# GpSimd instead of VectorE splits the 16 pieces of the output projection's weights

## The chip, the cores and the metric

The kernel runs on one core of a Trainium2 chip. The metric is the time of one execution on the device in microseconds (us). Engines are named as in the profile: PE is TensorE's matrix multiplier, DVE is VectorE, ACT is ScalarE, POOL is GpSimd, SP is SyncE, which here only issues DMAs.

## What is computed

The reference is one layer of a streaming encoder over 1024 prompt tokens and 64 sample tokens that see a cache of 2048 keys. All values are float32. Cut to what matters here:

```
n  = rms_norm(x, norm_attn_g)
q, k, v of 4 differential heads and of 8 stick-breaking heads = n @ w_in
differential:   a = softmax(q1 k1) - lam * softmax(q2 k2);  o = rms_norm(a @ v)
stick-breaking: z = q k / 8;  log_keep = log_sigmoid(-z)
                a = exp(log_sigmoid(z) + sum of log_keep over the later keys);  o = a @ v
h  = x + concat(o_diff, o_stick) @ w_out
y  = rms_norm(h + swiglu(h))
```

`w_out` is 1024 x 1024. The kernel multiplies float32 numbers in three passes: each factor is split into a rounded high part and the low rest, and high x high, high x low and low x high are added up. So every weight has to be split before use: high = round(w), low = w - high.

## The kernel before, in words

The program has four stages that follow each other on all engines: the input projection, attention (`attend`), the output projection with the norm behind it (`mix`), and the feed-forward layer (`feed`). The change lies in `attend`.

`attend` walks through 40 steps, 5 for each of 8 units; a unit is two heads. Steps 0 to 19 are differential attention, steps 20 to 39 stick-breaking. Four steps of a unit hold two blocks of 128 prompt rows each, and one holds the 64 sample rows of both heads. Every engine runs its own loop over iterations i and meets the others at semaphores only. In iteration i of the stick-breaking half PE turns the weights of step i (`turn`, transposes on line 1776), multiplies them with the values (lines 1802 to 1809), makes the scores of step i+3 (lines 1743 to 1760) and transposes two pieces of keys of the next unit (line 1722). ACT turns the scores into sigmoids (lines 1431, 1436), copies the turned weights out of PSUM (line 1445) and the high parts of keys and queries (lines 1397, 1399). DVE runs the products along the keys of step i+1 as scans (`survive`, line 1619: both inputs, the sigmoids `z` and a mask `near` or `far`, lie in SBUF), takes the low parts of keys (line 1524, one input in PSUM) and of queries (lines 1531, 1534), subtracts shifted values (`shift`, lines 1631, 1634), and splits pieces of `w_out`: `split_w_out` rounds a piece of 128 x 512 into `wo_hi` (line 1642, a CAST in the profile), `low_w_out` subtracts it into `wo_lo` (line 1649).

The order on DVE is the order of the code in its loop: scans and preparations of the iteration, then the shifts, then the pieces of `w_out` of that iteration. A table says which pieces go where:

```python
    for k, i in enumerate((21, 22, 24, 26, 27, 29, 31, 32, 33, 33, 34, 34, 35, 35, 36, 36)):
        wout_at.setdefault(i, []).append(k)
```

So pieces 0 to 7 are split one by one in iterations 21 to 32, and pieces 8 to 15 in pairs in iterations 33 to 36. Piece 8 (`EARLY`) also waits until PE has made all scores of units 0 to 6, since the upper half of `wo_hi` and `wo_lo` lies where keys of an earlier unit were.

Pieces come in through a ring of six slots in `staging`, which they share with keys, queries and shifted values. SP issues these loads in the same order; a slot is loaded again when its old content has been used up, and for a piece of `w_out` that is the count `wo_lo_done`. Two others wait for all 16 low parts: DVE itself before the first head norm of `mix` (line 903), and PE before its first product with `w_out` (line 2153). POOL makes small tables and masks early in `attend`, ending with `make_masks` before step 20, and then has nothing to do until `norm_heads_pool` at the start of `mix`.

Of the kernel before, what the change touches and what calls it, by code (L numbers as in the profile page):

```python
# [25 lines left out]
F32 = mybir.dt.float32  # L26
F32R = mybir.dt.float32r
ALU = mybir.AluOpType
# [8 lines left out]
BANK = 512  # L37
# [28 lines left out]
def rstd_pool(nc, pool, ms, sumsq, rstd, neg_half, width, done, count):  # L66

    nc.gpsimd.tensor_scalar(ms, sumsq, 1.0 / width, EPS, ALU.mult, ALU.add).then_inc(done, 1)
    pool.wait_ge(done, 2 * count + 1)
    nc.gpsimd.tensor_tensor(rstd, ms, neg_half, ALU.pow).then_inc(done, 1)  # L70
# [850 lines left out]
def norm_heads_pool(nc, pool, t, i):  # L921
    NT = t["seq"] // P + 1
    n = P if i < NT - 1 else t["dec"]
    NH = t["mixed1"].shape[1] // P
    pool.wait_ge(t["combined"], 5 * i + 2)
    rstd_pool(nc, pool, t["head_ms"][0:n, i % 2], t["head_sq"][0:n, i % 2], t["head_rstd"][0:n, i % 2],
              t["neg_half"][0:n, 0:NH], P, t["head_rstd_done"], i)


def attend(nc, t):  # L930
# [6 lines left out]
    NU, ND, SPU = 8, 4, 5  # L937
# [15 lines left out]
    EARLY = t["w_out"].shape[0] // P  # L953
# [7 lines left out]
    def is_sample(x):  # L961
        return x % SPU == sample_place(x)
# [40 lines left out]
    seg0, grp0, wt0, ready0 = [0], [0], [0], [0]  # L1003
# [13 lines left out]
    for x in range(NSTEP):  # L1017
        for g in range(len(groups(x))):
# [3 lines left out]
            else:  # L1022
                y, j = owner[grp0[x] + g + LAG] if grp0[x] + g + LAG < len(owner) else (NSTEP, grp0[x] + g + LAG - len(owner))
# [7 lines left out]
    prep_at, shift_at, wout_at = {}, {}, {}  # L1031
# [13 lines left out]
    KD = t["w_out"].shape[0] // P  # L1045
# [9 lines left out]
    raw_of, raw_list = {}, []  # L1055
# [28 lines left out]
    def slot_of(e):  # L1084

        return t["raw_order"][e % RAW]
# [20 lines left out]
    raw_landed = []  # L1107
# [4 lines left out]
    with ExitStack() as ctx:  # L1112
# [6 lines left out]
        def sem(name):  # L1119
            return ctx.enter_context(nc.semaphore(name))  # L1120
# [10 lines left out]
        raw = t["staging"][:].rearrange("p (s i n) -> p s i n", s=RAW, n=P)  # L1131
# [13 lines left out]
        raw_loaded = t["raw_loaded"]  # L1145
# [3 lines left out]
        wo_hi_done = sem("wo_hi_done")  # L1149
        wo_lo_done = sem("wo_lo_done")  # L1150
# [12 lines left out]
        scored = sem("scored")  # L1163
# [160 lines left out]
        @block.gpsimd  # L1324
        def _(pool):
            pool.wait_ge(*t["factors_split"])
            nc.gpsimd.memset(lowest[:], 0.0).then_inc(tables, 1)
            nc.gpsimd.iota(near[:], [[-1, seq]], base=seq - P, channel_multiplier=1,
                           allow_small_or_imprecise_dtypes=True).then_inc(tables, 1)
            pool.wait_ge(tables, 2)  # L1330
            last, behind = near[:, seq - P:], far[:, 0:P]
            nc.gpsimd.memset(behind, 1.0).then_inc(near_done, 1)
            pool.wait_ge(near_done, 1)
            nc.gpsimd.affine_select(out=behind, in_=behind, compare_op=ALU.is_gt, fill=-1.0, base=0,
                                    pattern=[[-1, P]], channel_multiplier=1).then_inc(near_done, 1)
            pool.wait_ge(near_done, 2)
            nc.gpsimd.tensor_tensor(last, last, behind, ALU.mult).then_inc(near_done, 1)
            pool.wait_ge(near_done, 3)
            nc.gpsimd.memset(near[0:CHUNK, seq - CHUNK:], MASKED).then_inc(near_done, 1)
            for k, a in enumerate(HALVES):  # L1340
                pool.wait_ge(tables, k + 2)
                nc.gpsimd.iota(far[a:a + CHUNK], [[-1, LIVE]], base=past, channel_multiplier=1,
                               allow_small_or_imprecise_dtypes=True).then_inc(tables, 1)

            pool.wait_ge(*t["sample_summed"])
            for q in qS_hi + qS_lo:
                for a in HALVES:
                    off = q[a:a + CHUNK, CHUNK - a:P - a].bitcast(mybir.dt.uint32)
                    nc.gpsimd.memset(off, 0).then_inc(zeroed, 1)
            pool.wait_ge(zeroed, 10)  # L1350

            def scale_lowest(x):
                pool.wait_ge(tables, 4)
                pool.wait_ge(biased, seg0[x + 1])
                nc.gpsimd.tensor_scalar(lowest[:, x % 4], lowest[:, x % 4], SLOPES[x // SPU], 0.0, ALU.mult,
                                        ALU.add).then_inc(lowest_scaled, 1)

            def make_masks():

                pool.wait_ge(biased, seg0[SB0])  # L1360
                pool.wait_ge(tables, 4)
                nc.gpsimd.memset(near[:], 0.0).then_inc(stripes, 1)
                pool.wait_ge(stripes, 1)
                nc.gpsimd.affine_select(out=near[:, seq - P:], in_=near[:, seq - P:], compare_op=ALU.is_gt, fill=1.0,
                                        base=0, pattern=[[-1, P]], channel_multiplier=1).then_inc(masks, 1)
                pool.wait_ge(masks, 1)
                nc.gpsimd.memset(far[:], 0.0).then_inc(stripes, 1)
                pool.wait_ge(stripes, 2)
                for k, a in enumerate(HALVES):
                    pool.wait_ge(masks, k + 1)  # L1370
                    nc.gpsimd.affine_select(out=far[a:a + CHUNK, past:], in_=far[a:a + CHUNK, past:],
                                            compare_op=ALU.is_gt, fill=1.0, base=0, pattern=[[-1, CHUNK]],
                                            channel_multiplier=1).then_inc(masks, 1)
                pool.wait_ge(masks, 3)

            for x in range(SB0):
                scale_lowest(x)
            make_masks()
            norm_heads_pool(nc, pool, t, 0)

        @block.scalar
# [132 lines left out]
        def _(dve):  # L1514
# [118 lines left out]
                    cur = v[u % 2][0:rows, place]  # L1633
                    nc.vector.tensor_tensor(cur, raw[0:rows, slot_of(e), 0], cur, ALU.subtract).then_inc(shifted, 1)

            def split_w_out(n):
                k, j = divmod(n, 2)
                e = raw_of["wout", n]
                if n == EARLY:
                    dve.wait_ge(scored, seg0[SPU * (NU - 1)])  # L1640
                dve.wait_ge(raw_loaded[slot_of(e)], raw_landed[e])
                nc.vector.tensor_copy(t["wo_hi"][k][:, j * BANK:(j + 1) * BANK],
                                      raw[:, slot_of(e)].rearrange("p a b -> p (a b)")).then_inc(wo_hi_done, 1)

            def low_w_out(n):
                k, j = divmod(n, 2)
                part = (slice(None), slice(j * BANK, (j + 1) * BANK))
                dve.wait_ge(wo_hi_done, n + 1)
                nc.vector.tensor_tensor(t["wo_lo"][k][part], raw[:, slot_of(raw_of["wout", n])].rearrange("p a b -> p (a b)"),
                                        t["wo_hi"][k][part].bitcast(F32), ALU.subtract).then_inc(wo_lo_done, 1)  # L1650

            def negative_lambda():

                dve.wait_ge(lam_act, 1)
                nc.vector.tensor_tensor(lam[:, 4:5], lam[:, 3:4], lam[:, 2:3], ALU.subtract).then_inc(lam_dve, 1)
                dve.wait_ge(lam_dve, 3)
                nc.vector.tensor_scalar(lam[:, 5:6], lam[:, 4:5], -LAM_INIT, None, ALU.add).then_inc(lam_dve, 1)
                dve.wait_ge(lam_dve, 4)
                nc.vector.tensor_copy(lam_rows[CHUNK:], lam[CHUNK:, 5:6]).then_inc(lam_dve, 1)
# [5 lines left out]
            for i in iterations:  # L1665
                if i == -1:
                    negative_lambda()
                    dve.wait_ge(lam_dve, 5)
                if i == 0:
                    far_distances()  # L1670
                if SB0 <= i + 1 < NSTEP:
                    survive(i + 1, 0)
                for s, slots in enumerate(SLICES):
                    if 0 <= i + JOIN < SB0 and s < (1 if is_sample(i + JOIN) else 2):
                        combine(i + JOIN, s)
                    for j in slots:
                        if 0 <= i + SCORE < SB0 and j < len(units(i + SCORE)):
                            read_scores(i + SCORE, j)
                        if SB0 <= i + 1 < NSTEP and j + 1 < ready0[i + 2] - ready0[i + 1]:
                            survive(i + 1, j + 1)  # L1680
                    for piece in pieces_of(i, s):
                        prepare(piece)
                for piece in shift_at.get(i, ()):
                    shift(piece)
                for n in wout_at.get(i, ()):
                    split_w_out(n)
                for n in wout_at.get(i, ()):
                    low_w_out(n)

            dve.wait_ge(wo_lo_done, 2 * KD)  # L1690
            norm_heads_dve(nc, dve, t, 0, "first")
# [1556 lines left out]
```

## Time and profile before

| what | value |
|---|---|
| median of three runs | 1408.41 us (1406.29 to 1408.46) |
| the profiled execution | 1405.33 us, of it span 1403.5 us |
| PE busy | 1357.6 us, 97% of the span |
| DVE busy | 998.1 us, 71% |
| ACT busy | 620.5 us, 44% |
| POOL busy | 453.8 us, 32% |
| stick-breaking half of `attend`, from step 20's first weights to PE's first product with `w_out` | about 434 to 576 us |

The span is the time from the first to the last instruction; 1.8 us lie around it. Busy time is an average over stages with different limits, so the stage in question is read by itself. In the timeline a row gives start, duration, engine, line, operation, output<-inputs, shapes and count, and in brackets the idle time before it with what ended it. Rows that follow each other without a gap are merged, and durations overlap by some 0.08 us, so the price of an instruction in a full queue is read from start to start.

### The profile page before, as it was taken

To read this page: it belongs to the slowest core of one execution; us is meant where nothing else is said; L and a number is where in the kernel's file an instruction comes from. 1 tells how busy PE (TensorE), PEld (TensorE's weight loads), DVE (VectorE), ACT (ScalarE), POOL (GpSimd) and SP (SyncE) were. 2 spreads that over 40 slices of the span, in tenths; PEclk is the share of its full clock that TensorE was granted. 3 is DMA by queue.
4 is the path that set the end of the run, shared out by engine and by line. 5 is a ranking of instruction groups with operands and counts; after the bars stand their busy time and mean duration, and the time that the engine had idled before them with its cause. 6 is when DMAs were issued, how large, how long until landed. Compare 5 with 4: busy or idle time off the path is not lost.

```text
span 1403.5 us, 23797 instructions
## 1 busy us (share of the span) xinstructions
PE 1357.6 (97%) x9152; PEld 1194.3 (85%) x9152; DVE 998.1 (71%) x1317; ACT 620.5 (44%) x1112; POOL 453.8 (32%) x416
## 2 busy tenths in 40 slices
PE   6999999989999999999799999999999999999997
PEld 5778888768888787788689999999999998788886
DVE  5896858698868999766686766565766666753466
ACT  6634333278887877333342132232132233533343
POOL 2133331200010000111274454454454454644354
PEclk9999999999999999999999999999999999999999
DMA  7265542465444555433134443444443448855554
GB/s 250 76 213 187 204 160 74 145 174 142 129 128 116 143 140 144 149 136 108 54 121 154 165 156 109 145 145 153 167 154 110 147 173 288 298 175 165 164 181 172
DMA packets 172200, 218.05 MB, mean 155 GB/s; under 512 B 19836, under 2 KB 110328, under 8 KB 170680
## 3 DMA queue, kind: packets, MB, share of 16 engines
q1 hardware_dynamic: 163416, 193.13, 42.5%
q0 software_dynamic: 3840, 12.58, 2.8%
q10 hardware_dynamic: 4832, 10.82, 2.1%
q8 instruction: 74, 1.21, 0.4%
q14 instruction: 38, 0.31, 0.1%
HBM read 152.98 MB, written 63.50 MB: 154 GB/s over the span
## 4 chain that ended last, share of the span: by engine, by line
PE 47%; DVE 1%; DMA 1%; issue 1%; ACT 0%; SPq 0%; POOL 0%; ACTq 0%; DVEq 0%
PE ps_feed L2997 11%; PE ps_feed L2998 11%; PE ps_feed L2999 11%; PE ps_feed L3028 4%; PE ps_feed L3027 4%; PE ps_feed L3026 4%; PE ps_feed L3042 1%; PE ps_feed L3043 1%; DMA aux<-in_w_down 1%; DMA aux<-t_dram 0%; DVE parts_early L2865 0%; DVE shared L2865 0%; DVE blocks L2843 0%; DVE blocks L2844 0%; DVE blocks L2910 0%
## 5 line engine op out<-in xcount | busy, mean ns | idle before, releaser
L792 PE MATMUL ps_proj<-shared 128*128 128x512 f32 x224 | 90.1, 402 | 2.1 <-DVE shared L546 1.2
L2678 ACT COPY aux<-ps_feed 128x544 f32<-128x544 f32 x22 | 13.5, 615 | 170.3 <-PE ps_feed L2999 170.3
L1445 ACT COPY aT<-ps_aT 128x512 f32<-128x512 f32 (+2 forms) x168 | 81.4, 528 | 16.7 <-PE ps_aT L1776 16.2
L793 PE MATMUL ps_proj<-shared 128*128 128x512 f32 x224 | 88.3, 394 | 0.0
L794 PE MATMUL ps_proj<-shared 128*128 128x512 f32 x224 | 88.1, 393 | 0.0
L2628 POOL TENSOR_TENSOR ring_more<-staging,ring_more 128x512 fp32r<-128x512 f32 x45 | 69.6, 1550 | 56.5 <-ACT ring_more L2664 56.3
L2628 POOL TENSOR_TENSOR shared<-staging,shared 128x512 fp32r<-128x512 f32 x41 | 60.0, 1468 | 83.4 <-ACT shared L2664 83.4
L1776 PE MATMUL ps_aT<-ident,z 128*128 128x128 f32 (+1 forms) x568 | 82.7, 279 | 3.4 <-DVE z L1619 2.1
L2892 DVE TENSOR_TENSOR blocks<-ps_feed,blocks 128x512 f32<-128x512 f32 x56 | 36.0, 682 | 66.2 <-PE ps_feed L3028 66.2
L1619 DVE TENSOR_TENSOR_SCAN z<-z,near 128x1024 f32<-128x1024 f32 (+7 forms) x64 | 81.4, 1334 | 0.0
L2997 PE MATMUL ps_feed<-shared,ring_more 128*128 128x272 f32 x264 | 76.6, 290 | 1.8 <-issue 1.8
L2997 PE MATMUL ps_feed<-parts_early,shared 128*128 128x272 f32 x256 | 74.5, 291 | 2.7 <-PEq L3184 2.7
L2999 PE MATMUL ps_feed<-shared,ring_more 128*128 128x272 f32 x264 | 76.2, 289 | 0.0
L1776 PEld LDWEIGHTS ps_aT<-ident,z 128*128 128x128 f32 (+1 forms) x568 | 63.3, 141 | 15.1 <-issue 7.4
L2998 PE MATMUL ps_feed<-shared 128*128 128x272 f32 x264 | 76.1, 288 | 0.0
L2998 PE MATMUL ps_feed<-parts_early,ring_more 128*128 128x272 f32 x264 | 76.1, 288 | 0.0
L2999 PE MATMUL ps_feed<-shared 128*128 128x272 f32 x264 | 76.1, 288 | 0.0
L2998 PE MATMUL ps_feed<-shared,ring_more 128*128 128x272 f32 x264 | 76.1, 288 | 0.0
L2999 PE MATMUL ps_feed<-parts_early,ring_more 128*128 128x272 f32 x264 | 76.0, 288 | 0.0
L2997 PE MATMUL ps_feed<-parts_early,ring_more 128*128 128x272 f32 x264 | 76.0, 288 | 0.0
L2997 PE MATMUL ps_feed<-shared 128*128 128x272 f32 x264 | 75.6, 286 | 0.0
L2998 PE MATMUL ps_feed<-parts_early,shared 128*128 128x272 f32 x256 | 74.6, 291 | 0.0
(372 smaller groups left out, 4520.3 us busy)
## 6 DMA issues: line engine op xcount, KB each, us to landing
staging<-s_dram SPq DMA_DIRECT2D x50, 256.0 KB, 4.4
staging<-in_w_gate SPq DMA_DIRECT2D x11, 1024.0 KB, 7.8
blocks<-in_w_up SPq DMA_DIRECT2D x11, 1024.0 KB, 5.4
blocks<-in_w_down SPq DMA_DIRECT2D x11, 1024.0 KB, 9.8
t_dram<-blocks SPq DMA_DIRECT2D x11, 1024.0 KB, 3.9
s_dram<-blocks SPq DMA_DIRECT2D x11, 1024.0 KB, 5.2
w_raw<-in_w_in SPq DMA_DIRECT2D x10, 1024.0 KB, 6.6
staging<-in_cache_sb_v POOLq DMA_DIRECT2D x31, 256.0 KB, 3.2
```

Of the source, the lines that this page charges most:

```text
L792: nc.tensor.matmul(res, a_hi[:, k, cols], b_hi[:, k], start=start, stop=False)
L793: nc.tensor.matmul(res, a_hi[:, k, cols], b_lo[:, k], start=False, stop=False)
L794: return nc.tensor.matmul(res, a_lo[:, k, cols], b_hi[:, k], start=False, stop=(k == HK - 1))
L1445: last = nc.scalar.copy(aT[:, G % AT, 0:f], ps_aT[:, G % 2, 0:f])
L1619: nc.vector.tensor_tensor_scan(back, back, mask[:, ::-1], 1.0, ALU.mult, ALU.max).then_inc(ready, 1)
L1776: last = nc.tensor.transpose(ps_aT[0:m, G % 2, k], z(x, at, m), t["ident"][:, :])
L2628: nc.gpsimd.tensor_tensor(w_lo, product_source(m)[0], w_hi.bitcast(F32), ALU.subtract).then_inc(w_lo_done, 1)
L2997: nc.tensor.matmul(res, w_hi[:, k], x_hi, start=(k == 0), stop=False)
L2998: nc.tensor.matmul(res, w_hi[:, k], x_lo, start=False, stop=False)
L2999: last = nc.tensor.matmul(res, w_lo[:, k], x_hi, start=False, stop=(k == HK - 1))
L3026: nc.tensor.matmul(res, a_hi[:, rows], b_hi, start=(k == 0), stop=False)
L3027: nc.tensor.matmul(res, a_hi[:, rows], b_lo, start=False, stop=False)
```

## The change

DVE loses `split_w_out` and `low_w_out` and the two loops that call them. POOL gets one function that does both for a piece, and calls it for all 16 pieces in a row, between `make_masks` and `norm_heads_pool`. The waits are the same: the piece has landed, the high part is written, and for piece 8 the scores. The table `wout_at` still sets the order of the loads on SP.

```diff
             make_masks()
+            for n in range(2 * KD):
+                split_w_out(n)
             norm_heads_pool(nc, pool, t, 0)
```
```diff
+            def split_w_out(n):
+                k, j = divmod(n, 2)
+                e = raw_of["wout", n]
+                part = (slice(None), slice(j * BANK, (j + 1) * BANK))
+                piece = raw[:, slot_of(e)].rearrange("p a b -> p (a b)")
+                if n == EARLY:
+                    pool.wait_ge(scored, seg0[SPU * (NU - 1)])
+                pool.wait_ge(raw_loaded[slot_of(e)], raw_landed[e])
+                nc.gpsimd.tensor_copy(t["wo_hi"][k][part], piece).then_inc(wo_hi_done, 1)
+                pool.wait_ge(wo_hi_done, n + 1)
+                nc.gpsimd.tensor_tensor(t["wo_lo"][k][part], piece, t["wo_hi"][k][part].bitcast(F32),
+                                        ALU.subtract).then_inc(wo_lo_done, 1)
```
```diff
-                for n in wout_at.get(i, ()):
-                    split_w_out(n)
-                for n in wout_at.get(i, ()):
-                    low_w_out(n)
 
             dve.wait_ge(wo_lo_done, 2 * KD)
```

On DVE, iterations 33 and 34 of the kernel before, from the last piece of keys to the scans of step 36 (in these lists the scan is written as SCALAR_TENSOR_TENSOR on `z` and `near`, the weights as `shared`):

```order
595 L1524 TENSOR_TENSOR kT_lo<-ps_z,kT_hi 128x512
596 L1631 TENSOR_TENSOR v<-staging,v 128x512
597 L1642 CAST shared<-staging 128x512 x2
598 L1649 TENSOR_TENSOR shared<-staging,shared 128x512 x2
599 L1619 SCALAR_TENSOR_TENSOR z<-z,near 128x1024 x2
600 L1619 SCALAR_TENSOR_TENSOR z<-z,near 128x128 x2
601 L1631 TENSOR_TENSOR v<-staging,v 128x512
602 L1642 CAST shared<-staging 128x512 x2
603 L1649 TENSOR_TENSOR shared<-staging,shared 128x512 x2
604 L1619 SCALAR_TENSOR_TENSOR z<-z,near 128x640 x2
```

The same stretch of DVE in the changed kernel (its lines stand 15 further down):

```order
579 L1539 TENSOR_TENSOR kT_lo<-ps_z,kT_hi 128x512
580 L1646 TENSOR_TENSOR v<-staging,v 128x512
581 L1634 SCALAR_TENSOR_TENSOR z<-z,near 128x1024 x2
582 L1634 SCALAR_TENSOR_TENSOR z<-z,near 128x128 x2
583 L1646 TENSOR_TENSOR v<-staging,v 128x512
584 L1634 SCALAR_TENSOR_TENSOR z<-z,near 128x640 x2
```

The four instructions of each pair of pieces are gone, and the scans follow the shifted values directly.

On POOL, the end of the masks and the first head norm in the kernel before:

```order
109 L1367 MEMSET far 128x2112
110 L1371 AFFINE_SELECT far<-far 64x64 x2
111 L68 TENSOR_SCALAR head_stats<-head_stats 128x4
112 L70 TENSOR_TENSOR head_stats<-head_stats,neg_half 128x4
113 L1942 UNCONDITIONAL_BRANCH
```

The last piece and the first head norm in the changed kernel (thirty more such rows stand between the masks and these):

```order
141 L1384 CAST shared<-staging 128x512
142 L1386 TENSOR_TENSOR shared<-staging,shared 128x512
143 L68 TENSOR_SCALAR head_stats<-head_stats 128x4
144 L70 TENSOR_TENSOR head_stats<-head_stats,neg_half 128x4
145 L1937 UNCONDITIONAL_BRANCH
```

A copy and a subtraction for each of 16 pieces now stand on POOL ahead of the first head norm.

## Rows read from the trace of the kernel before

**Rows 1.** Busy time by stretch: us, PE, PEld, DVE, ACT, POOL, PEclk, DMA, GB/s

```profile
448.00:523.00 75.00, 73.17 (x822) 60.16 (x822) 68.87 (x75) 58.88 (x129) 0.00 (x0) 1.00 0.55 152
523.00:572.00 49.00, 46.06 (x549) 37.56 (x549) 48.10 (x53) 33.95 (x72) 0.00 (x0) 1.00 0.46 127
```

**Rows 2.** Waits of PE, 411 to 572 us: total us, times, longest

```profile
PE ps_aT L1776 <- DVE z L1619: 2.1, 4, 0.9
...
PE ps_aT L1776 <- ACT aT L1445: 1.1, 4, 0.4
...
PE ps_z L1756 <- DVE shared L1524: 0.6, 1, 0.6
PE ps_z L1756 <- DVE kT_lo L1524: 0.5, 1, 0.5
```

**Rows 3.** Timeline of DVE, the end of the stage

```profile
531.78 0.42 DVE L1642 CAST shared<-staging 128x512 fp32r<-128x512 f32 x1
...
532.85 5.09 DVE L1619 TENSOR_TENSOR_SCAN z<-z,near 128x768 f32<-128x768 f32 x4
537.86 0.66 DVE L1524 TENSOR_TENSOR kT_lo<-ps_z,kT_hi 128x512 fp32r<-128x512 f32 x1
...
539.04 0.76 DVE L1642 CAST shared<-staging 128x512 fp32r<-128x512 f32 x2
...
540.91 5.10 DVE L1619 TENSOR_TENSOR_SCAN z<-z,near 128x1024 f32<-128x1024 f32 x4
...
561.79 10.09 DVE L1619 TENSOR_TENSOR_SCAN z<-z,near 128x896 f32<-128x896 f32 x8
```

**Rows 4.** Timeline of PE behind the last scan, and of ACT ahead of 537.86

```profile
572.26 1.09 PE L1776 MATMUL ps_aT<-ident,z 128*128 128x128 f32 x8
...
575.92 0.50 PE L2153 MATMUL ps_feed<-shared,mT_hi 128*128 128x512 f32 x1
...
535.60 0.58 ACT L1397 CAST kT_hi<-ps_z 128x512 fp32r<-128x512 f32 x1
```

**Rows 5.** Timeline of POOL and DVE around 410 us, and POOL's idle time behind

```profile
410.13 1.58 DVE L1602 SCALAR_TENSOR_TENSOR z<-z,ratio 128x768 f32<-128x768 f32 x2
...
409.36 0.96 POOL L1362 MEMSET near<- 128x1024 f32 x1
410.46 0.83 POOL L1364 TENSOR_SCALAR_AFFINE_SELECT near<-near 128x128 f32<-128x128 f32 x1
...
573.33 0.20 POOL L68 TENSOR_SCALAR head_stats<-head_stats 128x4 f32<-128x4 f32 x1 [159.35 <-DVE head_stats L905]
...
1.23 0.29 POOL L3144 TENSOR_SCALAR_AFFINE_SELECT ident<-ident 128x128 f32<-128x128 f32 x1 [0.25 <-POOL neg_half L3142]
```

**Rows 6.** Timeline of DVE and POOL in `feed`, where both subtract

```profile
699.70 2.43 DVE L2761 TENSOR_TENSOR shared<-blocks,shared 128x2176 fp32r<-128x2176 f32 x1 [1.67 <-ACT shared L2672]
...
745.25 0.69 DVE L2843 TENSOR_TENSOR blocks<-blocks 128x512 f32<-128x512 f32 x1
745.86 1.78 DVE L2844 TENSOR_TENSOR blocks<-blocks 128x512 f32<-128x512 f32 x1
...
757.74 0.71 DVE L2813 TENSOR_TENSOR blocks<-ps_feed,blocks 128x544 f32<-128x544 f32 x1
...
700.26 3.02 POOL L2628 TENSOR_TENSOR ring_more<-staging,ring_more 128x512 fp32r<-128x512 f32 x1 [1.08 <-ACT ring_more L2664]
...
757.24 1.29 POOL L2628 TENSOR_TENSOR shared<-staging,shared 128x512 fp32r<-128x512 f32 x1 [0.37 <-ACT shared L2664]
```

**Rows 7.** SP's issues of pieces 8 to 11, and issue to landing of all

```profile
533.63 0.91 SPq L1211 DMA_DIRECT2D staging<-in_w_out x2
...
536.08 0.98 SPq L1211 DMA_DIRECT2D staging<-in_w_out x2
...
DMA to landing us min/median/max: 3.2/3.5/4.8
```

**Rows 8.** Timeline of DVE and PE earlier in the stage

```profile
470.71 0.69 DVE L1524 TENSOR_TENSOR shared<-ps_z,shared 128x512 fp32r<-128x512 f32 x1 [1.95 <-ACT shared L1397]
...
479.45 4.54 DVE L1619 TENSOR_TENSOR_SCAN z<-z,far 128x2112 f32<-128x2112 f32 x1
...
484.87 1.04 PE L1776 MATMUL ps_aT<-ident,z 128*128 128x128 f32 x8
```

More of the change, by code:

```diff
@@ L1634, in shift @@
                     nc.vector.tensor_tensor(cur, raw[0:rows, slot_of(e), 0], cur, ALU.subtract).then_inc(shifted, 1)
[L1636 to L1650, printed above, removed]
             def negative_lambda():
```

## The prediction

> **What bounds the kernel now.** I read the page's chain of waits first: it is PE nearly all the way, so only what makes PE wait can change the time. Then the busy times of the stage that the change touches [rows 1]. From 448 to 523 us PE is busy 73.2 of 75 us and DVE 68.9; from 523 to 572 us PE falls to 46.1 of 49 and DVE rises to 48.1. So there are two parts: first PE sets the pace and DVE has a little room, and at the end DVE has none. POOL does nothing in either.
>
> The waits of PE say the same [rows 2]. Over the whole stage it waits 2.1 us for scans, in four waits that the timeline puts into the last part, 1.1 us for ACT's copies of the turned weights, which follow the scans, and once each 0.6 and 0.5 us for a low part of keys. That is 4.3 us, and no speed of DVE can give back more than that.
>
> The timeline of DVE shows the end [rows 3]. From 537.86 us DVE has no gap until the last scan ends at 561.79 + 10.09 = 571.88. PE turns the weights of this scan from 572.26 on, and its first product with w_out starts at 575.92, with no idle time between [rows 4]. So whatever DVE gains or loses up to 571.88 moves PE's end of the stage, gains only up to PE's own waits, losses almost in full. Everything behind the stage just shifts.
>
> **What is removed from DVE.** From 539.04 to 540.91 a pair of pieces costs 1.87 us from start to start [rows 3]. There are four pairs in this stretch: 7.5 us. Piece 7 ahead of it costs 532.85 - 531.78 = 1.07 us. With it gone DVE would come to the last keys (now 537.86) at 536.8, and ACT has their high part ready at 535.60 + 0.58 = 536.2 [rows 4], so this gain is kept. Without any new cost the last scan would end 8.55 us sooner, at 563.3.
>
> The seven pieces ahead of that (0 to 6), at about 1.07 us each, lie where DVE regularly runs into a wait for ACT, such as the 1.95 us at 470.71 [rows 8]; ACT there waits for PE. Their removal only makes such waits longer. What it can give is PE's two waits for low parts of keys, 0.6 + 0.5 us [rows 2]; since GpSimd may take part of it back I count half, -0.6 us.
>
> **What is added on POOL.** 16 copies and 16 subtractions, in 159 us in which POOL has no work [rows 5]. Only the first head norm is queued behind them. By itself that would be free. But POOL and DVE don't run freely beside each other. In feed both subtract 128x512 tiles out of SBUF [rows 6]: DVE takes 0.69 us alone at 745.25 and 1.78 us for the next one, during a subtraction of POOL. At 700.26 POOL's subtraction takes 3.02 us instead of 1.29 while DVE is in a long one of 2.43 us. The two take turns, each for a whole instruction. A DVE operation with one input in PSUM isn't held: 0.71 us at 757.74, in the middle of a POOL subtraction. So a POOL subtraction costs DVE 1.78 - 0.69, some 1.10 us, if DVE stands at an operation with both inputs in SBUF. A scan reads z and a mask, both in SBUF, and DVE's time in this stretch is nearly all scans. No row shows a scan beside a POOL operation; I take the turn-taking from the subtractions.
>
> The copy has no row on POOL. From above it is bounded by the subtraction (1.29 us long, 1.10 held), from below by filling: 0.96 us for 128x1024 [rows 5], half of it 0.48, of which I count 0.45 as held. I take 0.6 us, nearer to the filling, since a copy has one input stream, as filling has one output stream. That a POOL operation with one input also takes turns is seen at 410.46: 0.83 us beside a DVE operation on two SBUF inputs, 0.29 for the same operation on a tile of the same size elsewhere [rows 5]. The copy is not below zero, since it adds nothing that could free DVE.
>
> The Trainium skill (GPSIMD Engine Reference, Engine selection) calls one-input operations on GpSimd "roughly line-rate"; at its 1.2 GHz an estimate is 512 / 1.2 = 0.43 us, and the sum below would be 2.1 instead of 3.4. No row here shows it.
>
> **How many of them collide.** Pieces 8 to 11 are issued from 533.63 and 536.08 on and land 3.5 us later, the first at 537.1 [rows 7]. From there each POOL operation waits for the running scan and then holds up the next one, so a piece takes two scans (1.27 us each on average: the twelve of the two last rows take 5.10 + 10.09 us [rows 3]) and its own 1.7 us, about 4.2 us. Eight pieces run from 537.1 to about 571. All of this lies inside DVE's busy stretch, so all 16 collide, but for the first copy, which starts beside the keys (one input in PSUM) and holds only the other half. The later four pieces need slots that pieces 8, 9, 10 and a shifted value free; each load takes under 4.8 us against POOL's 4.2 per piece and three pieces of lead, so they don't come late.
>
> DVE therefore loses 8 x 1.10 + 8 x 0.6 - 0.3 = 13.3 us and saves 8.55: its last scan ends 4.75 us later, at 576.6. Behind the last scan PE has a little to win back: it now starts 0.4 us after the scan, and half of the eight transposes at 572.26 (0.5 us) don't need it; I count 0.7. POOL is done five us before DVE, so the waits for all 16 low parts end nothing. **Sum: 4.75 - 0.7 - 0.6 = +3.4 us.** The profiled execution of 1405.33 us would become 1408.7; the median of the runs stands 3.1 above that execution, and gives 1411.8.
>
> With the copy at 0.45 the sum is +2.2, with 1.10 it is +7.4. The sign turns at a copy of 0.18 us.
>
> **The rivals.**
>
> Scans aren't held (faster). A scan of 2112 elements takes 4.54 us [rows 8], a subtraction of 2176 takes 2.43 [rows 6], about half, so the path to SBUF may stand open half the time, and POOL could run beside it. For it: no row has the two together. Against it: every subtraction in rows 6 with two SBUF inputs is held for whole instructions, the long one too. Then DVE's last scan ends near 563.3 and PE gains what it waits, at most 4.3 us and more likely 3.5: 1404.9.
>
> The Trainium skill (SBUF — State Buffer, "SBUF: two separate sides") calls the pair of ports an exclusive lock between a GpSimd operation that reads SBUF and a DVE operation "with two SBUF inputs", held for the whole instruction. By that rule this rival falls and the sum stays at +3.4. The trace agrees for subtractions (1.78 against 0.69 us); no row shows a scan.
>
> The earlier pieces cost too (slower still). Between 448 and 531 us DVE is ahead of PE by little: the sample scan that ends at 479.45 + 4.54 = 483.99 is needed at 484.87 [rows 8], 0.9 us later. A piece on POOL costs DVE 1.7 us where it saved 1.07. If pieces fall on such scans and the next wait for ACT doesn't take it up, each costs 0.6 us and more; for the eight (0 to 7) that adds some 4 us: 1415.8. It decides only if pieces land just ahead of the sample scans.
>
> Half the collisions miss. If DVE wins the turn more often, or POOL does several pieces while DVE is at keys, the 13.3 us fall to about 8 and the sum to 8 - 8.55 - 0.7 - 0.6 = -1.9: 1406.5.
>
> **How the numbers follow.** A measurement can tell about 0.2%, 2.8 us, from no change. Forecast 0.60, of it slower 0.40 (a copy above about 0.52 us) and within 0.2% 0.20; its own range is 1410.0 to 1415.8. Scans not held 0.20, of it faster 0.12 and within 0.08. Earlier pieces cost too 0.12, slower. Half miss 0.08, of it within 0.06, and 0.01 on either side. Together: faster 0.13, same 0.34, slower 0.53. The range goes from 1405.5 to 1417.0: it leaves out the better part of the first rival and the worst of the second, under 2 in 10.
>
> **What would show it.** Right: scans behind 537 us stretched by about 1.1 and 0.6 us in turn, POOL's subtractions above 1.29 us, the last scan ending near 576 us after the same start, and PE waiting for scans by some 7 us instead of 2.1. Wrong: scans of unchanged length, with PE's waits on them gone; or a POOL copy far from 0.6 us. If PE's waits grow already before 531 us, the second rival holds.

## The result

The change makes the kernel slower by about 5 us: 1412.47 us (median of 7 runs, 1410.52 to 1415.74) against 1407.49 (7 runs, 1404.47 to 1408.51), a ratio of 1.0037 with a 95% interval of 1.0024 to 1.005. The profiled execution of the kernel after took 1410.52 us with a span of 1408.7, that of the kernel before 1405.33 with 1403.5. So the forecast of 1411.8 has the right side and two thirds of the size: +3.4 us forecast, some +5 measured. It gets there on a road that the kernel doesn't take: the last scan ends 3.0 us earlier than before, not 4.75 later.

The busy times by stretch of the kernel after (us, PE, PEld, DVE, ACT, POOL, PEclk, DMA, GB/s) answer to [rows 1]; the later rows are new, and one row of the kernel before for the same 4 us follows them.

```profile
448.00:523.00 75.00, 74.28 (x836) 61.23 (x834) 68.72 (x65) 59.73 (x131) 14.90 (x12) 1.00 0.54 152
523.00:572.00 49.00, 45.97 (x555) 37.71 (x555) 44.62 (x31) 34.10 (x73) 36.11 (x15) 1.00 0.38 110
...
576.00:580.00 4.00, 1.66 (x7) 1.25 (x8) 3.50 (x7) 1.21 (x4) 1.59 (x2) 0.70 0.81 225
580.00:584.00 4.00, 4.00 (x10) 2.97 (x10) 1.65 (x3) 0.00 (x0) 1.59 (x2) 0.50 0.24 93
```

```profile
580.00:584.00 4.00, 4.00 (x21) 3.28 (x20) 2.58 (x4) 1.16 (x3) 0.00 (x0) 1.00 0.54 154
```

Up to 523 us PE is now busy 1.1 us more: the two waits for low parts of keys [rows 2] are gone. Up to 572 nothing is lost. The loss lies behind: from 576 to 580 PE does little, and from 580 to 584 its granted clock is 0.50, the lower of its two levels (1.2 GHz), at which it runs 10 matmuls where the kernel before ran 21.

What DVE and POOL do at the end of the stage, DVE first (timeline; start, duration), answers to [rows 3]:

```profile
535.19 0.67 DVE L1539 TENSOR_TENSOR kT_lo<-ps_z,kT_hi 128x512 fp32r<-128x512 f32 x1
...
536.41 7.96 DVE L1634 TENSOR_TENSOR_SCAN z<-z,near 128x1024 f32<-128x1024 f32 x4
544.29 1.72 DVE L1646 TENSOR_TENSOR v<-staging,v 128x512 f32<-128x512 f32 x1
545.93 7.95 DVE L1634 TENSOR_TENSOR_SCAN z<-z,near 128x640 f32<-128x640 f32 x4
553.80 0.62 DVE L1649 TENSOR_TENSOR v<-staging,v 64x128 f32<-64x128 f32 x1
554.35 4.54 DVE L1634 TENSOR_TENSOR_SCAN z<-z,far 128x2112 f32<-128x2112 f32 x1
558.82 10.06 DVE L1634 TENSOR_TENSOR_SCAN z<-z,near 128x896 f32<-128x896 f32 x8
575.76 0.69 DVE L903 TENSOR_TENSOR staging<-staging 128x512 f32<-128x512 f32 x1 [6.88 <-DMA staging<-mixedT]
```

```profile
540.26 3.14 POOL L1386 TENSOR_TENSOR shared<-staging,shared 128x512 fp32r<-128x512 f32 x1
543.35 0.74 POOL L1384 CAST shared<-staging 128x512 fp32r<-128x512 f32 x1
...
552.74 1.54 POOL L1384 CAST shared<-staging 128x512 fp32r<-128x512 f32 x1
554.36 15.59 POOL L1386 TENSOR_TENSOR shared<-staging,shared 128x512 fp32r<-128x512 f32 x1
569.90 0.61 POOL L1384 CAST shared<-staging 128x512 fp32r<-128x512 f32 x1
570.59 1.28 POOL L1386 TENSOR_TENSOR shared<-staging,shared 128x512 fp32r<-128x512 f32 x1
...
572.50 1.27 POOL L1386 TENSOR_TENSOR shared<-staging,shared 128x512 fp32r<-128x512 f32 x1
```

In steps 35 and 36 the two engines take turns as forecast: four scans of 5.10 us now take 7.96. Then the turns stop. Piece 13's subtraction is asked for at 554.36, 0.01 us after the sample scan has begun, and GpSimd gets nothing until the last of nine scans ends at 558.82 + 10.06 = 568.88. These nine have the lengths that they had before (4.54 and 10.06 us). VectorE is done early; pieces 13 to 15 are late, the last at 573.77. No other copy or subtraction of GpSimd in this trace takes more than 3.5 us.

What hangs on these pieces shows in the issues of SP, in ACT and in PE:

```profile
571.95 0.32 SPq L880 DMA_DIRECT2D staging<-mixed  x1
...
575.69 0.62 ACT L1962 CAST mT_hi<-staging 128x512 fp32r<-128x512 f32 x1 [3.43 <-DMA staging<-mixedT]
576.22 0.37 ACT L1460 COPY aT<-ps_aT 128x256 f32<-128x256 f32 x1
```

```profile
572.91 1.09 PE L1804 MATMUL ps_o<-aT,v 128*64 128x128 f32 x16
576.64 0.44 PE L1804 MATMUL ps_o<-aT,v 128*64 128x128 f32 x4 [2.63 <-ACT aT L1460]
578.78 0.77 PE L2148 MATMUL ps_feed<-shared,mT_hi 128*128 128x512 f32 x1 [1.71 <-DVE mT_lo L2024]
579.35 0.63 PE L2149 MATMUL ps_feed<-shared,mT_hi 128*128 128x512 f32 x1
...
584.04 0.79 PE L2129 MATMUL ps_feed<-ident,staging 128*128 128x128 f32 x4
```

The next stage reads its first tile `mixed` into a slot of the ring in which a late piece lies, so the load is issued at 571.95, just behind piece 14's subtraction. With the load of the same tile's `mixedT` that follows it at once, it has landed at 575.7. ACT's first step on it stands in ACT's order ahead of the last copy of turned weights (576.22), for which PE waits 2.63 us; then PE waits 1.71 us more for the low part that VectorE makes of the same tile. In the kernel before the same load and the same places of PE were these:

```profile
565.31 0.32 SPq L880 DMA_DIRECT2D staging<-mixed  x1
```

```profile
574.68 1.31 PE L1809 MATMUL ps_o<-aT,v 128*64 128x128 f32 x20
575.92 0.50 PE L2153 MATMUL ps_feed<-shared,mT_hi 128*128 128x512 f32 x1
...
578.83 0.60 PE L2134 MATMUL ps_feed<-ident,staging 128*128 128x128 f32 x4
```

That closes the sum. PE reaches its last batch of values 574.68 - 572.91 = 1.77 us sooner (0.27 of it from ahead of the first scan of this half). From there to the first product it takes 5.87 us instead of 1.24, a loss of 4.63. From the first product to the next transposes it takes 5.26 us instead of 2.91, a loss of 2.35, since its clock is at the lower level (0.63 us a product instead of 0.40). -1.77 + 4.63 + 2.35 = +5.21 us, and the two profiled executions differ by 5.19.

### The profile page after: what moved, and what is told of

It reads as the page before. It is cut to its first block, busy times and chain, and to the rows that moved or that the text cites. A ratio compares the mean times of both kernels' runs of the same rounds, so it can differ in the third digit from the quotient of the medians.

```text
span 1408.7 us, 23797 instructions
## 1 busy us (share of the span) xinstructions
PE 1360.1 (97%) x9152; PEld 1195.9 (85%) x9152; DVE 996.2 (71%) x1285; ACT 620.5 (44%) x1112; POOL 509.6 (36%) x448
## 4 chain that ended last, share of the span: by engine, by line
PE 47%; DMA 1%; DVE 1%; issue 1%; SPq 0%; ACT 0%; POOL 0%; ACTq 0%; DVEq 0%
PE ps_feed L2992 11%; PE ps_feed L2993 11%; PE ps_feed L2994 11%; PE ps_feed L3023 4%; PE ps_feed L3022 4%; PE ps_feed L3021 4%; PE ps_feed L3037 1%; PE ps_feed L3038 1%; DMA aux<-in_w_down 1%; DMA aux<-t_dram 0%; DVE parts_early L2860 0%; DVE blocks L2838 0%; DVE blocks L2839 0%; POOL shared L2628 0%; DVE blocks L2905 0%
## 5 line engine op out<-in xcount | busy, mean ns | idle before, releaser
L1634 DVE TENSOR_TENSOR_SCAN z<-z,near 128x1024 f32<-128x1024 f32 (+7 forms) x64 | 90.5, 1476 | 0.0
```

The source lines that it names most:

```text
L1634: nc.vector.tensor_tensor_scan(back, back, mask[:, ::-1], 1.0, ALU.mult, ALU.max).then_inc(ready, 1)
```

## The experiments

The two theories at the start. **A**: the late pieces are to blame, which GpSimd can't finish beside the last nine scans, and what waits for them (the load, ACT, PE, the clock). **B**: the turns themselves cost it, by what they take from VectorE.

**Pieces 12 to 15 in other slots of the ring.** Two empty entries stand ahead of piece 12, so that the slots of the first tile of `mixed` come free early.

```
             for piece in table.get(i, ()):
+                if (kind, piece) == ("wout", 12):
+                    raw_list += [("skip", None)] * 2
                 raw_of[kind, piece] = len(raw_list)
...
```

The lines that pass over the empty entries are left out here.

> The changed kernel, with the last four pieces moved on by two places in the ring, so that the two slots into which the first head norm's input is loaded no longer hold the two pieces that GpSimd finishes last. Theory A (the loss comes from loads that wait for GpSimd's late pieces): the first load of mixed is issued near 565 us instead of 572, PE's 2.6 and 1.7 us waits ahead of its first product with w_out go, no half clock follows them, and the time ends 1 to 2 us below the kernel before. Theory B (the loss comes from scans that GpSimd makes longer): the time stays 4 to 5 us above the kernel before.

Measured: 1409.56 us (11 runs), 1.0020 [1.0011, 1.0029] of the kernel before, against 1.0037 for the kernel after. That lies between the two theories: 2.7 us above the kernel before, where A had 1 to 2 below and B 4 to 5 above. The load is issued at 565.01, as before the change, and still PE waits. VectorE's and PE's rows:

```profile
574.11 0.69 DVE L903 TENSOR_TENSOR staging<-staging 128x512 f32<-128x512 f32 x1 [4.93 <-POOL shared L1397]
...
577.13 0.47 PE L2159 MATMUL ps_feed<-shared,mT_hi 128*128 128x512 f32 x1 [2.61 <-DVE mT_lo L2035]
```

The wait for the slot explains about 2.4 us (0.0017 of 1407). When it goes, a second wait on the same late pieces takes its place, which theory A hadn't reckoned with: VectorE waits for all 16 low parts before its first step of the next stage. PE idles 2.61 us instead of 4.34, and the half clock is shorter. The subtraction of piece 13 took 15.59 us here too.

**Only pieces 0 to 7 on GpSimd, and only pieces 8 to 15.** The others are split on VectorE as in the kernel before. Shown is GpSimd's loop against the kernel after; VectorE's loops, which come back for the others, are left out.

```
-            for n in range(2 * KD):
+            for n in range(0, 8):
                 split_w_out(n)
```

```
-            for n in range(2 * KD):
+            for n in range(8, 16):
                 split_w_out(n)
```

> Pieces 0 to 7 on GpSimd, pieces 8 to 15 on VectorE as in the kernel before. Theory A: nothing is late at the end; PE's two waits for low parts of keys go, 1 to 1.5 us below the kernel before. Theory B, and the second rival of the prediction (the earlier pieces cost too): 0 to 4 us above it.

> Pieces 0 to 7 on VectorE as before, pieces 8 to 15 on GpSimd. Theory A: the whole loss is here, 5 to 7 us above the kernel before, with the last GpSimd subtractions held up during the last scans and the same waits of PE. Theory B: 3 to 5 us above it, with a last scan that ends later than before.

Measured: pieces 0 to 7 on GpSimd 1404.92 us (11 runs), 0.9986 [0.9977, 0.9996]: 1.9 us faster than the kernel before. Pieces 8 to 15 on GpSimd 1413.87 (4 runs), 1.005 [1.0037, 1.0064]: 7.0 slower. The halves add up to 5.1, what the whole change costs. The early half is a gain: PE is busy 74.36 of the 75 us up to 523, and the two waits for keys are gone. In the late half one operation of POOL is held again, this time a copy, that of piece 14:

```profile
560.28 15.06 POOL L1386 CAST shared<-staging 128x512 fp32r<-128x512 f32 x1
```

It is asked for 0.12 us before that kernel's sample scan begins (560.40), and it too runs only when the last scan has ended (574.94). So it is neither the piece nor the kind of operation.

**The kernel after once more**, without a change.

> The changed kernel once more, to see whether the long hold of one GpSimd subtraction (15.6 us in the first trace, behind twelve VectorE scans without a gap) comes again. If it follows from the order of the work, it comes again at the same piece with 14 to 16 us. If it is chance, the subtraction gets its turn behind the first scan, as earlier ones did, and VectorE's last scan ends 3 to 5 us later.

Measured: 1411.39 us (one run); the subtraction of piece 13 takes 15.59 us again and PE waits 3.02 and 1.71 us. It is no accident of one execution.

**Pieces 0 to 11 on GpSimd, 12 to 15 on VectorE.** This keeps the turns of step 35 and half of those of step 36 and takes away what is asked for beside the last nine scans. Again only GpSimd's loop is shown.

```
-            for n in range(2 * KD):
+            for n in range(0, 12):
                 split_w_out(n)
```

> Pieces 0 to 11 on GpSimd, 12 to 15 on VectorE as in the kernel before. Against the run with pieces 0 to 7 on GpSimd (1404.92, last scan ending at 571.52) VectorE loses two pairs, 2 x 1.88 = 3.8 us, and its operations are held by four subtractions and four copies, 4 x (1.10 + 0.37) = 5.9 us at most. Theory A (the collisions cost that, and the kernel after is slow by its last four pieces alone): the last scan ends 1 to 2 us later, at 572.5 to 573.5, no operation of GpSimd takes over 4 us, the load of the next stage's first tile is issued before 568, TensorE has no wait over 1.5 us and no half clock, and the time is 1405.5 to 1407. If the first four of the late pieces are what is dear: 1408 or more.

Measured: 1406.49 us (12 runs), 1.0001 [0.999, 1.0012]. The turns of pieces 8 to 11 are all there; the scans of step 35 take the same 7.95 us (VectorE's timeline):

```profile
536.48 7.95 DVE L1636 TENSOR_TENSOR_SCAN z<-z,near 128x1024 f32<-128x1024 f32 x4
544.35 1.71 DVE L1648 TENSOR_TENSOR v<-staging,v 128x512 f32<-128x512 f32 x1
545.98 6.54 DVE L1636 TENSOR_TENSOR_SCAN z<-z,near 128x640 f32<-128x640 f32 x4
...
560.83 10.08 DVE L1636 TENSOR_TENSOR_SCAN z<-z,near 128x896 f32<-128x896 f32 x8
```

Against the run with pieces 0 to 7, VectorE loses 2.86 + 1.05 + 1.45 = 5.4 us to turns and saves two pairs, 3.75: 1.6 us. The medians differ by 1.57, though their intervals overlap a little. One part of the expectation missed: the last scan ends at 570.91, not 572.5 to 573.5. The profiled execution with pieces 0 to 7 was the late one: its first scan of this half starts at 426.68 us against 424.44 here, and from 283 to 301 us, long before, its granted clock is 0.62 against 0.81. So the lengths, not the places, are to be compared: from the last keys to the end of the last scan 35.65 us against 34.01, 1.6 more. Another missed as well: TensorE has a wait of 1.9 us for a scan between 555 and 560, and its clock stands at 0.72 from 560 to 566. VectorE sets the end there, and the time didn't suffer.

So the turns cost 1.6 us for four pieces, and moving the last four pieces too costs 0.0036 of 1407, 5.0 us. Theory A holds for the size; B is right in kind and pays a third as much for as many pieces.

**Why is GpSimd shut out?** Six runs ask. In the first, piece 13's subtraction isn't asked for until the sample scan has ended; in the next two, 4 and 20 empty fillings on GpSimd delay it by 0.6 and 3.2 us (the diff shows the one with 4).

```
                 pool.wait_ge(wo_hi_done, n + 1)
+                if n == 13:
+                    pool.wait_ge(ready, ready0[37] + 1)
```

```
+                if n == 13:
+                    for d in range(4):
+                        nc.gpsimd.memset(lowest[:, d % 4], 0.0).then_inc(stripes, 1)
+                        pool.wait_ge(stripes, 3 + d)
```

> The kernel after; GpSimd's subtraction of piece 13 (the one that took 15.59 us in the kernel after) is not asked for until VectorE's sample scan of 4.54 us, the first of the nine back to back, has ended. Theory A (GpSimd gets its turn behind any scan if it hasn't waited as long as that one of 4.54 us): the subtraction gets its turn behind the first or second scan of the eight that follow and takes 1.3 to 3.5 us; the scans behind 559 us are stretched by about 1.1 and 0.4 us in turn, the last scan ends near 572 to 573 us instead of 568.9, the three last pieces are done by 570 instead of 573.8, the load of the next stage's first tile is issued by 568 instead of 571.95, and the kernel comes out 1 to 4 us faster than the kernel after. Theory B (these eight scans let nothing in, whatever the wait before): the subtraction begins near 559, is held until the last scan ends near 569, the scans keep their lengths, and the time is that of the kernel after, 1410 to 1413.

> The kernel after, with four empty fillings of 0.12 us each on GpSimd ahead of piece 13's subtraction, so that it is asked for some 0.5 us later, clearly behind the start of the sample scan instead of in the same 0.01 us. Theory A1 (it is only the coincidence with the scan's start that shuts GpSimd out): it gets its turn when the sample scan ends, takes 4 to 5.5 us, and the scan behind it is stretched by 1.1 us. Theory A2 (a wait of more than some 3 us is what shuts it out): still held to the end of the nine scans, some 15 us. Theory B (the eight last scans let nothing in): the same 15 us.

> The kernel after, with twenty empty fillings of 0.12 us each on GpSimd ahead of piece 13's subtraction, so that it is asked for some 2.5 to 3 us later, in the second half of the sample scan of 4.54 us. Theory A1 (coincidence) and A2 (the long wait): it waits about 2 us for the scan's end, as other operations of GpSimd do, gets its turn and takes 3 to 4 us; the next scan is stretched by 1.1 us. Theory B (the eight last scans let nothing in): some 13 us, to the end of the nine scans.

Measured: 1413.07 us (4 runs), 1.0049 [1.0035, 1.0062], and 1412.0 and 1413.91 for the delays (one run each). POOL's row of the first:

```profile
559.92 10.92 POOL L1388 TENSOR_TENSOR shared<-staging,shared 128x512 fp32r<-128x512 f32 x1 [4.75 <-DVE z L1636]
```

With the two delays the subtraction is asked for at 556.07 and 559.83 and takes 14.94 and 12.34 us. In all three it runs only when the last scan has ended. Neither the coincidence with the scan's start nor a wait that has grown too long is the cause: a request made 0.22 us into the first scan of step 38 (559.70) isn't served at any of the next seven borders between scans. Theory A of the first run and A1 and A2 of the third, by which it would have been served, are refuted. The twenty fillings, which read nothing, ran at 0.11 us each beside the sample scan, which kept its 4.54 us.

In two more runs VectorE has a short instruction ahead of each scan of step 38, first a filling of one column, then an addition of one column.

```
+                if x == 38:
+                    nc.vector.memset(inv_sum[:, j, 0, 0:1], 0.0).then_inc(inverted, 1)
                 dve.wait_ge(kept, segs - seg0[SB0])
```

```
+                if x == 38:
+                    nc.vector.tensor_tensor(inv_sum[:, j, 0, 0:1], row_sum[:, j, 0, 0:1], row_sum[:, j, 0, 0:1],
+                                        ALU.add).then_inc(inverted, 1)
```

> The kernel after, with a one-column filling on VectorE (no input, 0.1 us or less) ahead of each of the four scans of step 38, so that the sample scan and these scans no longer follow each other directly. Theory C (GpSimd is shut out only where one scan follows another in this stretch; an instruction between them that reads nothing in SBUF lets it in): piece 13's subtraction gets its turn behind the sample scan and takes 4 to 8 us instead of 15.59, the four scans of step 38 are stretched by 1.1 and 0.4 us in turn. Theory D (VectorE keeps GpSimd out of these nine scans whatever stands between): still some 15 to 16 us.

> The same with a one-column addition of two SBUF inputs on VectorE (some 0.1 us) ahead of each of the four scans of step 38 instead of the filling. Theory C1 (only an instruction without SBUF inputs opens the door): the subtraction takes 15 to 16 us as in the kernel after, although the run with the filling lets it in. Theory C2 (any other instruction between two scans): 4 to 8 us here too. Theory D: 15 to 16 us in both runs.

Measured: 1411.99 and 1411.64 us (one run each); POOL's rows, first with the filling, then with the addition:

```profile
555.80 15.71 POOL L1386 TENSOR_TENSOR shared<-staging,shared 128x512 fp32r<-128x512 f32 x1
```

```profile
554.68 15.87 POOL L1386 TENSOR_TENSOR shared<-staging,shared 128x512 fp32r<-128x512 f32 x1
```

A short instruction between the scans (0.06 and 0.12 us in the trace) doesn't open them. In the last run of this group, piece 7's subtraction is held back until the first scan of step 33, whose four scans have the shapes of step 38.

```
+                if n == 7:
+                    pool.wait_ge(ready, ready0[33] + 1)
```

> The kernel after; GpSimd's subtraction of piece 7 (521.31 us, beside VectorE's keys) is not asked for until the first scan of step 33 has ended. The four scans of step 33 have the same shapes as those of step 38 (896, 896, 256, 256), but lie in the middle of the stage, with keys (one input in PSUM) behind them. Theory E (scans of these shapes let nothing in): the subtraction is asked for near 525 us, is held until the keys behind the fourth scan begin near 527.7, and takes some 4 us; the scans of 256 stay at 0.66 us. Theory F (it is the end of the stage that shuts GpSimd out, where nothing but scans is left): it gets its turn behind the second scan near 526.6, takes about 3 us, and the first scan of 256 is stretched from 0.66 to 1.7 us.

Measured: 1410.67 us (one run). POOL's row, then VectorE's:

```profile
524.64 2.85 POOL L1388 TENSOR_TENSOR shared<-staging,shared 128x512 fp32r<-128x512 f32 x1 [2.83 <-DVE z L1636]
```

```profile
524.41 2.00 DVE L1636 TENSOR_TENSOR_SCAN z<-z,near 128x896 f32<-128x896 f32 x1
526.32 1.70 DVE L1636 TENSOR_TENSOR_SCAN z<-z,near 128x256 f32<-128x256 f32 x1
527.95 0.66 DVE L1636 TENSOR_TENSOR_SCAN z<-z,near 128x256 f32<-128x256 f32 x1
```

Here the subtraction is asked for 0.23 us into a scan, as at step 38, gets its turn at the next border and holds up the next scan, 1.70 instead of 0.66 us. So it isn't the shapes. Scans of the same shapes let GpSimd in at 526 us and shut it out at 560.

Nor is it that VectorE's inputs lie ready only at the end. In the kernel after ACT finishes the sigmoids of step 36 at 534.10, 11.8 us before the first scan that reads them (545.93), and those of step 38 at 548.74, 10.1 us before theirs (558.82); at step 36 GpSimd is let in, at step 38 it isn't. ACT's last row for either step:

```profile
533.08 1.02 ACT L1446 ACTIVATE z<-ps_z 128x1024 f32<-128x1024 f32 x1
...
548.10 0.64 ACT L1446 ACTIVATE z<-ps_z 128x512 f32<-128x512 f32 x1
```

What differs at the end of the stage stays open; excluded are accident, the exact time of the request, a long wait, the shapes, the kind of GpSimd's operation, inputs that lie ready, and scans that follow each other without anything between. No run changes what the other engines and the DMAs do at that time.

**ScalarE makes the high parts of pieces 8 to 15.** Pieces 0 to 7 stay on GpSimd, and VectorE makes the low parts of 8 to 15. Nothing of GpSimd is left beside the last scans, and a third of VectorE's late splitting goes to an engine that has room.

```
                     for piece in pieces_of(i, s):
                         prepare(piece)
+                    if s == 1:
+                        for n in wout_at.get(i, ()):
+                            if n >= EARLY:
+                                high_w_out(n)
...
+            def high_w_out(n):
...
+                act.wait_ge(raw_loaded[slot_of(e)], raw_landed[e])
+                nc.scalar.copy(t["wo_hi"][k][:, j * BANK:(j + 1) * BANK],
+                               raw[:, slot_of(e)].rearrange("p a b -> p (a b)")).then_inc(wo_hi_done, 1)
...
```

> Pieces 0 to 7 on GpSimd as in the kernel after; of pieces 8 to 15 ScalarE makes the high parts (eight copies of about 0.6 us each, placed in the middle of its steps) and VectorE the low parts (eight subtractions of 0.6 us). Nothing of GpSimd runs beside VectorE's last scans. If VectorE alone sets the last stretch, eight copies at 0.35 us leave it, 2.7 us, the last scan ends near 569 instead of 571.5 us and PE's first product with the output weights starts near 574 instead of 575.6: 1403 to 1404, some 3 us under the kernel before. If ScalarE's copies come in the way of its copies of the turned weights, or VectorE waits for the high parts, the gain goes and the time is 1405 to 1408.

Measured: 1403.81 us (11 runs), 0.998 [0.9971, 0.9989]: 3.0 us under the kernel before, the fastest of all. VectorE's last scans and PE behind them:

```profile
557.69 10.10 DVE L1650 TENSOR_TENSOR_SCAN z<-z,near 128x896 f32<-128x896 f32 x8
```

```profile
572.55 0.50 PE L2185 MATMUL ps_feed<-shared,mT_hi 128*128 128x512 f32 x1
```

The last scan ends at 567.79 and PE starts on w_out at 572.55, with no idle time ahead and no fall of the clock. ACT's eight copies take 4.7 us in all, and VectorE waits for them once, 0.89 us. Only a part of the 3.0 us comes from these copies: against the run with pieces 0 to 7 on GpSimd alone the medians differ by 1.1 us, and the two intervals overlap. In the traces the length from the last keys to the end of the last scan is 32.33 us against 34.01 there, 1.7 less.

## Why the prediction was right, and where it wasn't

- **What bounds the kernel**: right, though not by the first reading. The page's chain of waits reaches back only to some 696 us, behind this stage, and says nothing of it; the busy times and PE's waits carry the point. The last part of the stage decides, and all that moved the time lies there or just behind.
- **What leaves VectorE** (8.55 us): right in size. From the keys to the end of the last scan VectorE takes 33.69 us instead of 34.02 although 7.5 us of pieces are gone; the turns of ten operations put 7.1 us back. The keys themselves come 2.67 us sooner (535.19 instead of 537.86), not 1.07.
- **The price of a turn**: the subtraction as forecast. A scan of 1024 columns takes 3.37 us behind one instead of 2.28, +1.09. The copy was mis-sized: it held the next scan for 0.37 us (2.63 against 2.26) where I took 0.6 and put the lower bound at 0.45. Alone the copy takes 0.61 us, longer than the half filling of 0.48, but it holds a scan for less than its own length. The filling was no bound for it: the twenty fillings of the run with the larger delay held no scan and weren't held. The rival "scans aren't held" fell with these rows. With 0.37 for the copy the prediction's own sum would be +1.7. Its side values leave the half of the first copy at 0.3 throughout: with 1.10 the sum is +7.2 and not +7.4, and the sign turns at 0.14 and not 0.18. The first two scans of step 35, in the kernel after and in the kernel before:

```profile
536.41 3.37 DVE L1634 TENSOR_TENSOR_SCAN z<-z,near 128x1024 f32<-128x1024 f32 x1
...
539.70 2.63 DVE L1634 TENSOR_TENSOR_SCAN z<-z,near 128x1024 f32<-128x1024 f32 x1
```

```profile
540.91 2.28 DVE L1619 TENSOR_TENSOR_SCAN z<-z,near 128x1024 f32<-128x1024 f32 x1
...
543.12 2.26 DVE L1619 TENSOR_TENSOR_SCAN z<-z,near 128x1024 f32<-128x1024 f32 x1
```

- **The Trainium skill** (SBUF — State Buffer, "SBUF: two separate sides") says that a VectorE instruction with two SBUF inputs contends with a GpSimd instruction that reads SBUF, and that whoever starts first has the ports for its whole instruction. The scans of steps 33, 35 and 36 agree that one waits for the other, with 1.03 to 1.09 us for a subtraction that takes 1.28 alone; for the copy of 0.61 us they show 0.37, less than the whole. Which engine comes next when both are waiting is another matter: the run on step 33 and those on step 38 show both answers.
- **How many collide** (all 16 late operations, 13.3 us): wrong. Five subtractions at about 1.05 and five copies at 0.37 did: 7.1 us. Of the other six the first copy lay beside the keys, as forecast, one subtraction stood still, and four operations came behind the last scan. PE waits for scans 2.3 us, not the 7 that were to show the prediction right. The step that failed is "each POOL operation waits for the running scan and then holds up the next one", which holds up to 554 us and not behind it. Up to the end of the stage it is the third rival that came true, "Half the collisions miss", which had a chance of 0.08: its 8 us of collisions and its sum of -1.9 stand against 7.1 and -1.77.
- **"POOL is done five us before DVE, so the waits for all 16 low parts end nothing"**: the step on which the path failed. POOL is done 4.9 us after DVE (573.77 against 568.88), and what had been covered became the end: the slot for the first tile of `mixed`, ACT's copy of turned weights, which is queued behind a step on that tile, and the low part that VectorE makes of it. Together 4.63 us. VectorE's wait for all 16 low parts ends nothing while the load is later still; it takes over when the slot is free (4.93 us in the run with other slots). I had named only the waits for all 16 low parts and not the load, though the diff moves the freeing of a slot to GpSimd. The lateness needed no rare event, only a GpSimd that loses its turns; I had seen "DVE wins the turn more often" as a gain (in the third rival).
- **The clock**: not foreseen. Behind the waits of 2.63 and 1.71 us PE's granted clock is 0.70 from 576 to 580 and 0.50 from 580 to 584, and that costs 2.35 us more.
- **The gain from the earlier pieces**: I counted half of PE's two waits for keys, 0.6 us. Both went, 1.1 us, and PE was 1.77 us ahead by its last values. The run with pieces 0 to 7 alone shows the worth of this, 1.9 us. The rival "the earlier pieces cost too" is refuted by it.
- **The size**: forecast +3.4, measured +5.2 between the profiled executions. It came near by luck, because two errors cancel: up to the end of the stage it was 5.2 us too high (+3.4 against -1.77), by the turns that didn't come; for the late pieces and the clock 7.0 us (4.63 + 2.35) were left out.

## What to carry to other kernels

A wait that is covered because another engine "is done in time" is only as good as that engine's claim on what it shares; if it can be starved by back-to-back work of its neighbour, price the case in which it comes last, and follow every semaphore and buffer slot that it frees. Work that GpSimd does beside VectorE is a gain where VectorE has slack (0.9986 with eight early pieces), about even where they take turns (1.0001 with twelve) and a loss where VectorE runs without a break into a deadline. When one engine is short at the end of a stage, look first for one that has room and doesn't take turns with it: eight pieces on GpSimd where VectorE has slack and eight copies on ScalarE where it has none brought 3.0 us together (1.9 and about 1.1, the second not clear of the noise), where sixteen pieces on GpSimd cost 5.0.

## What the runs showed of the hardware that I hadn't expected

- A GpSimd operation of 0.6 or 1.3 us can stand for 10.9 to 15.9 us behind VectorE's scans, past seven to nine borders; it did so in all nine kernels with pieces 13 to 15 on GpSimd. Scans of the same shapes in the middle of the stage let it in at the first border (2.85 us in all). Why is open.
- A GpSimd copy 128x512 from SBUF to SBUF takes 0.61 us alone and stretches a scan by 0.37; a subtraction takes 1.28 alone and stretches it by 1.03 to 1.09. Fillings of 0.11 us, which only write, ran beside a scan of 4.54 us without a change to either.
- PE's clock fell to the lower level behind waits of 2.63 and 1.71 us with 0.44 us of work between them, and also, for a shorter time, behind a single wait of 2.61 us (the run with other slots) and of 1.89 us (twelve pieces: 0.72 from 560 to 566). At the lower level w_out's products took 0.63 us instead of 0.40.
